# A fourth set of shifted rows, and a convolution four mixer steps behind its gated input

### What does this kernel compute?

```python
x = x + 0.5 * swiglu(rmsnorm(x, g1), w_gate1, w_up1, w_down1)        # D 1024, hidden 2816
h = rmsnorm(x, g2)
glu_a, glu_b, q, k, v, g_conv, g_attn = split(h @ w_in)
u = causal_depthwise_conv(glu_a * sigmoid(glu_b), dw_w, dw_b)         # width 31
conv_out = silu(layernorm(u)) @ w_proj
attn_out = sliding_window_gqa_sinks(rope(q), rope(k), v, sinks) @ w_o # window 128
merged = sigmoid(g_conv + b) * conv_out + sigmoid(g_attn + b) * attn_out
x = x + merged @ w_out
x = x + 0.5 * swiglu(rmsnorm(x, g3), w_gate2, w_up2, w_down2)
out = rmsnorm(x, g4)
```

### Which lines change?

The ring of shifted rows has four sets in place of three, so has the ring of gated inputs, and the convolution of a chunk stands four steps of the loop behind its gated input. The loop has one attention step more for that, and the ones after it one less: the layer norm's steps come one attention step later (k 15 to 19 in place of 14 to 18), while the first gate projections keep theirs (k = 19).

```diff
-NRR = 3
-LAG = 3
+NRR = 4
+LAG = 4
@@ mixer_stream
         while k < UNITS + 4:
             at()
-            if k < UNITS + 3:
+            if k < LAG + 16:
                 s(("lna", t, 2 * (k - LAG - 11)))
                 s(("lna", t, 2 * (k - LAG - 11) + 1), (("lna", t, 2 * (k - LAG - 11)), 0.0))
@@ build_nc
-        uT = sb("uT", [128, 3, NT], BF16)
+        uT = sb("uT", [128, 4, NT], BF16)
...
-        ul = sems("ul", 3)
+        ul = sems("ul", 4)
@@ VectorE, glu
-                    out = uT[:, i % 3, 0:N]
-                    dve.wait_ge(ul[i % 3], ul[i % 3].of(i - 3))
+                    out = uT[:, i % 4, 0:N]
+                    dve.wait_ge(ul[i % 4], ul[i % 4].of(i - 4))
@@ SyncE, glu and uin
-                    dma(out=ush_d[cc][:, b0:b0 + N], in_=uT[:, u % 3, 0:N]).then_inc(ul[u % 3].h, ul[u % 3].mark(u))
+                    dma(out=ush_d[cc][:, b0:b0 + N], in_=uT[:, u % 4, 0:N]).then_inc(ul[u % 4].h, ul[u % 4].mark(u))
...
-                        sp.wait_ge(ul[u % 3], ul[u % 3].of(u))
+                        sp.wait_ge(ul[u % 4], ul[u % 4].of(u))
...
-                    sp.wait_ge(ul[u % 3], ul[u % 3].of(u))
+                    sp.wait_ge(ul[u % 4], ul[u % 4].of(u))
```

### What did one profiled run look like?

One profiled execution on the slowest core, in us unless ns is written; L12 is line 12 of the kernel. 1 busy time (PEld: TensorE's weight loads), 2 busy tenths in 40 slices (PEclk: granted clock), 3 DMA queues, 4 the chain that ended last, 5 costly groups with the idle time before them and its releaser, 6 DMA issues.

```text
span 1724.2 us, 27918 instructions; the slowest of 8 cores (1708.5 to 1724.2 us)
## 1 busy us (share of the span) xinstructions
PE 1618.9 (94%) x9060; PEld 740.5 (43%) x9060; DVE 848.6 (49%) x1465; ACT 532.0 (31%) x1211; POOL 473.4 (27%) x535
## 2 busy tenths in 40 slices
PE   5899999998969999899999999999999999999996
PEld 2355555444324444334444443444443444443443
DVE  3444432555782345677234567842456682332432
ACT  3311112323452223344233234522323362211211
POOL 1001023223341332544212233412224551202002
PEclk8999999999989999999999999999999999999998
DMA  9798759788656668995854593465669875434532
GB/s 211 151 221 180 139 106 181 180 211 205 178 138 168 176 169 205 206 196 93 247 192 145 157 227 100 145 204 142 198 173 232 176 242 188 148 123 157 185 119 99
DMA packets 111292, 297.98 MB, mean 173 GB/s; under 512 B 13936, under 2 KB 35696, under 8 KB 110960
## 3 DMA queue, kind: packets, MB, share of 16 engines
q1 hardware_dynamic: 91040, 228.84, 42.7%
q0 software_dynamic: 19392, 66.27, 24.7%
q10 hardware_dynamic: 720, 1.09, 0.2%
HBM read 301.32 MB, written 67.37 MB: 214 GB/s over the span
## 4 chain that ended last, share of the span: by engine, by line
PE 80%; DMA 6%; DVE 6%; issue 3%; ACT 2%; POOL 1%; SPq 1%; DVEq 0%; ACTq 0%; POOLq 0%
PE ps L671 52%; PE ps L704 16%; PE ps L801 3%; PE ps L742 2%; PE psb L671 2%; DMA wac<-ws 2%; DMA RR<-ush 1%; DMA S<-xT 1%; PE psb L759 1%; DMA ws<-wall 1%; PE ps L778 1%; DMA ush<-uT 1%; PE ps L767 1%; DMA ws<-wd 1%; DVE tm L992 1%
## 5 line engine op out<-in xcount | busy, mean ns | idle before, releaser
L671 PE MATMUL ps<-xnF,ws 128*128 128x512 bf16 x2464 | 558.2, 382 | 22.4 <-DVE tm L992 13.4
L671 PEld LDWEIGHTS ps<-xnF,ws 128*128 128x128 bf16 x2464 | 238.5, 98 | 328.5 <-issue 56.4
L671 PE MATMUL ps<-xnM,ws 128*128 128x512 bf16 x1536 | 353.2, 383 | 5.7 <-DVE xnM L981 4.6
L704 PE MATMUL ps<-Hb,ws 128*128 128x512 bf16 x1232 | 270.7, 379 | 3.5 <-DMA ws<-wd 3.4
L992 DVE SCALAR_TENSOR_TENSOR tm<-tm,ps 128x512 f32<-128x512 f32 (+1 forms) x198 | 127.1, 642 | 261.4 <-ACT tm L859 259.2
L671 PEld LDWEIGHTS ps<-xnM,ws 128*128 128x128 bf16 x1536 | 147.8, 98 | 188.0 <-issue 23.4
L859 ACT ACTIVATE tm<-ps 128x512 f32<-128x512 f32 (+1 forms) x198 | 110.2, 559 | 364.2 <-PE ps L671 364.1
L704 PEld LDWEIGHTS ps<-Hb,ws 128*128 128x128 bf16 x1232 | 119.7, 98 | 150.9 <-issue 9.2
L1146 POOL TENSOR_TENSOR acc<-acc,tm 128x512 f32<-128x512 f32 x56 | 72.5, 1294 | 346.8 <-ACT tm L827 342.7
L671 PE MATMUL ps<-cq,ws 128*128 128x512 bf16 (+1 forms) x992 | 150.2, 306 | 2.9 <-DVE cq L981 2.8
L995 DVE SCALAR_TENSOR_TENSOR Hb<-tm,ps 128x512 bf16<-128x512 f32 x154 | 105.8, 687 | 43.7 <-PE ps L671 37.5
(11 more groups left out here) (155 smaller groups left out, 1510.7 us busy)
## 6 DMA issues: line engine op xcount, KB each, us to landing
ws<-wac SPq DMA_DIRECT2D x225, 512.0 KB, 4.7
ws<-wall POOLq DMA_DIRECT2D x77, 512.0 KB, 8.5
wac<-ws SPq DMA_DIRECT2D x70, 512.0 KB, 7.9
ws<-wdc SPq DMA_DIRECT2D x64, 352.0 KB, 3.2
RR<-ush SPq DMA_DIRECT2D x128, 135.0 KB, 6.9
ws<-wd POOLq DMA_DIRECT2D x48, 352.0 KB, 6.8
wdc<-ws SPq DMA_DIRECT2D x32, 352.0 KB, 6.3
outT<-X SPq DMA_DIRECT2D x32, 256.0 KB, 3.0
```

The lines of the kernel that those rows point to most:

```text
L671: m = mul(p[:, 0:N], lhsT=w[:, c, sub * 128:sub * 128 + 128], rhs=rhs[:, c, 0:N], start=c == 0, stop=c == 7)
L704: m = mul(p[:, 0:N], lhsT=w[:, j, :], rhs=h[:, fc, 0:N], start=fc == 0, stop=fc == NFC - 1)
```

### How fast was the old version?

| | |
|---|---|
| measured, median of 3 runs | 1957.85 us (1843.24 to 2008.26) |
| the profiled execution | 1725.26 us, span of its slowest core 1724.2 us |
| spans of the 8 cores | 1708.5 to 1724.2 us, granted clock 0.978 to 0.984 |
| TensorE busy | 1618.9 us (94%) |
| VectorE, ScalarE, GpSimd busy | 49%, 31%, 27% |
| moved by DMA | 297.98 MB, mean 173 GB/s |
| chain that ended last | TensorE 80%, DMA 6%, VectorE 6% |

### What happened to the run time?

The kernel needs nearly the same time, 0.29% more.

The change makes the kernel slightly slower: 1734.12 us in the median (22 executions) against 1730.76 us for the kernel before (22 executions), a ratio of 1.0029 with a 95% interval of 1.0020 to 1.0038. In some executions of any of these kernels a group of four cores, or both groups, is granted a lower clock and the time is some per cent longer; the medians here are over all executions, the ratios and their intervals over the others alone (18 of 22 for each kernel), and all three executions behind the 1957.85 us ahead of the prediction were of the long kind. The 1724.2 us of the profiled span were the better measure of the kernel.

A forecast was written before the change was run, and what follows sets the result against it. The prediction took TensorE as the bound (busy 1618.9 of 1724.2 us); -10.8 us of waits for shifted rows plus 3 us of loss gave about -8 us, 0.45%, so 1949 us on the measured 1957.85 us, between 1925 and 1975.

The forecast's parts named there:

- within 2%: Whole kernel: the class with no change of 2%, given a chance of 0.88, against 0.05 faster and 0.07 slower.
- The gain that I had counted on: TensorE's idle time ahead of the convolution's 1024 matmuls, waiting for shifted rows: almost all of 10.8 us, 0.6% of the span.
- The base: Whole kernel: the measured 1957.85 us, to which the gain of 0.45% was applied to give 1949 us.
- A third step of distance between the load of the shifted rows and the convolution removes TensorE's waits for them.: Ahead of the convolution's matmuls: a third step should remove almost all of 10.8 us of waits in 5 places.
- So the span falls by about that much.: Whole span: the removed waits count as won, -10.8 us of 1724, with no bytes, matmuls or vector work added.
- the sum: Whole span: -10.8 + 3, about -8 us of 1724, or 0.45%.
- What moves is the tail of each tile, and it costs 3 us over the four tiles.: Last convolution and layer norm come one attention step later, which may lengthen TensorE's stand: 3 us lost over four tiles.
- The rival to the slow side: Layer norm, tables and output gates meet: 15 us stand in all four tiles, 45 us, 2.6%, about 2009 us; chance 0.07 slower.

### Why was the prediction wrong?

The prediction was 0.45% faster (1949 us, between 1925 and 1975 us), and "within 2%" as the likeliest class. That there is no change of 2% held; the sign of the small effect and the time did not. The kernel took 1734.12 us against 1730.76 us, 0.29% slower. The main cause is one step that moved without being named in the diff: in the last tile the final norm of an earlier tile came to stand among FFN steps, and TensorE stood for 5.5 us on all eight cores (point 4). The gain that I had counted on did not come, because another wait took the place of the one removed (point 3).

1. **The base.** The predicted time was worked out from the median of three executions, 1957.85 us, though the profiled execution on the same page took 1725.26 us. The kernel before takes 1730.76 us. A gap of 13% between the measured median and a profiled execution was a reason to doubt the median, and I scaled to it all the same. This step alone puts the predicted time 227 us too high, and the whole range with it.

2. **"A third step of distance between the load of the shifted rows and the convolution removes TensorE's waits for them."** This was right as a mechanism. Those waits were 1.6 to 10.8 us on a core of the kernel before and are gone on every core of the changed one. The 10.8 us were the sum of the worst core alone; the mean of the eight cores is 5.3 us.

3. **"So the span falls by about that much."** This step failed: the sum took the whole 10.8 us as won. With the longer lag TensorE reaches the next stand instead. In the first two tiles a weight load on GpSimd's queue waits for the copy of that buffer's last block to DRAM (14.5 us in one place), a small column that the softmax needs waits behind it, then VectorE, then TensorE: about 4 us more on a core before the convolution's result is out of its PSUM bank and 5.7 us more at the softmax's transposes (means of the profiled executions, the latter over all tiles). That these stands kept the gain from showing was tested by two runs. With GpSimd's loads issued up to six steps later (and the final norm put back, point 4) the changed kernel ran at 0.9922 of the kernel before, while the same later loads at the old lag gave 1.0000. What they free is 0.8%, 13.2 us on the slowest core and 8.3 us in the mean of the eight cores. That is more than the waits for shifted rows had been (5.3 us in that mean), and the clock is part of it: behind such stands TensorE is granted half the clock for a while. In the first two tiles its idle time fell by 5.5 us and its time at half the clock by 6.8 us, worth about 3.4 us by estimate.

4. **"What moves is the tail of each tile, and it costs 3 us over the four tiles."** This was the main error. I looked for the loss where the diff moves steps, in the layer norm beside the position tables. There the largest stand even shrank, from 11.2 to 10.6 us. The main cause of the measured loss is a step that the diff doesn't name. The scheduler merges the mixer's and the FFN's steps into one list, so the added attention step drew FFN steps forward, and in the last tile the final norm of an earlier tile (6.4 us on VectorE) came to stand among FFN steps, whose PSUM banks (TensorE's result buffers) only VectorE frees. TensorE stood there for 5.5 us on all eight cores, and on the core read closely it then took 9.98 us at half the clock for matmuls that take 7.07 us at the full one. With this one step put back and all else kept, the stand shrank to 0.5 us and the ratio to the kernel before went from 1.0029 (1.0020 to 1.0038) to 1.0002 (0.9986 to 1.0017), about 5 us of 1730. With the longer lag in the last tile alone the ratio was even 1.0058 (1.0040 to 1.0076).

5. **The rival to the slow side** spoke of a stand of about 15 us in every tile, 2.6% in all. What came was a single stand of about a third of that length, in one tile, on another step.

What stays open: whether the larger rings at the old lag cost anything (1.0018, with an interval of 1.0000 to 1.0037), and what makes up the part of the 1.0058 that the last tile doesn't cover. Every reading of waits and of the clock is from one profiled execution of a kernel.

### What carries over to other kernels?

Where one scheduler makes the order for all engines, a changed distance changes the place of every step behind it and which buffer each load gets; compare the two lists of steps, and look for long blocks on the engine that frees TensorE's banks, before you trust a sum made from the lines of the diff. A wait that a buffer removes is worth its length only if the next wait on the same stretch is shorter: look in the table of waits for the engines behind it, here a load queued on the engine that also feeds the softmax. A stand costs its length and, where the granted clock falls behind it, the slower matmuls too (5.51 us and 2.9 us here). Two changes that each measure nothing can be worth something together: here the longer lag with the final norm put back (1.0002) and the later loads (1.0000) made 0.9922.

### What did the runs show that I had not expected?

The copies of weight blocks to DRAM (512 KB) took 8.4 us in the median to land after the change, one 10.9 us from its issue at 394.73 us, and a load that needed the buffer of such a copy held the whole queue of GpSimd for 14.5 us. The load's own issue takes GpSimd 0.58 us. So an engine that is busy for 27% of the span could hold up TensorE, which is busy for more than 90% of it, by 6.1 us at once.

One block of 6.4 us on VectorE cost TensorE 5.5 us in one place and nothing in another. In the kernel before, the same block moved directly ahead of two FFN steps left the time as it was (1.0000); the banks of those steps had last held gate projections, which ScalarE empties.
